# S5's input products in six turns with gate weights in column quarters, and RG-LRU's tail without a barrier

**Profiler page.** One profiled execution on the slowest core, in us unless ns is written; L12 is line 12 of the kernel. 1 busy time (PEld: TensorE's weight loads), 2 busy tenths in 40 slices (PEclk: granted clock), 3 DMA queues, 4 the chain that ended last, 5 costly groups with the idle time before them and its releaser, 6 DMA issues.

```text
span 3023.3 us, 48572 instructions; the slowest of 8 cores (3002.3 to 3023.3 us)
## 1 busy us (share of the span) xinstructions
PE 2840.7 (94%) x17778; PEld 1381.9 (46%) x17778; DVE 1476.2 (49%) x2743; ACT 1354.4 (45%) x2262; POOL 133.8 (4%) x207
## 2 busy tenths in 40 slices
PE   6899999999788799999999799999999999999997
PEld 3444444444233344444456444444444444444444
DVE  2655464654788535565578564311214564212225
ACT  4545344343999653344432125343335445333353
POOL 1000000000000000000013100000000000000000
PEclk8999999999899899999999899999999999999998
DMA  9205123132000613232024914113114004113002
GB/s 189 53 7 91 29 63 68 57 74 49 1 1 3 99 19 67 52 73 52 33 101 139 105 8 84 29 29 56 24 33 78 1 3 85 29 29 56 1 1 115
DMA packets 90509, 157.73 MB, mean 52 GB/s; under 512 B 28684, under 2 KB 33060, under 8 KB 88232
## 3 DMA queue, kind: packets, MB, share of 16 engines
q0 software_dynamic: 48576, 92.54, 19.2%
q1 hardware_dynamic: 41704, 62.09, 7.1%
HBM read 218.25 MB, written 28.88 MB: 82 GB/s over the span
## 4 chain that ended last, share of the span: by engine, by line
PE 81%; DVE 8%; issue 5%; ACT 4%; DMA 2%; POOL 0%; DVEq 0%; ACTq 0%; POOLq 0%; SPq 0%
PE ps L804 74%; PE ps L1170 2%; DMA W<-w_in_a 2%; DVE p_tab L1812 1%; PE ps L1209 1%; PE ps L1218 1%; DVE xn_l_t L1787 1%; PE ps L808 1%; DVE p_tt L1812 1%; DVE p_tab L1818 1%; DVE xc L2287 0%; PE ps L962 0%; PE ps L1184 0%; ACT L1338 0%; DVE p_tab L1815 0%
## 5 line engine op out<-in xcount | busy, mean ns | idle before, releaser
L804 PE MATMUL ps<-hb_l,W 128*128 128x512 bf16 (+1 forms) x5120 | 936.6, 343 | 23.1 <-DVE x L1799 18.9
L804 PE MATMUL ps<-xn_l_t,W 128*128 128x512 bf16 (+1 forms) x5120 | 943.0, 343 | 11.1 <-ACT rl L1405 4.7
L1799 DVE TENSOR_TENSOR x<-ps,x 128x512 f32<-128x512 f32 (+1 forms) x720 | 423.1, 597 | 1016.3 <-PE ps L804 1013.9
L1405 ACT ACTIVATE rl<-ps 128x512 f32<-128x512 f32 (+1 forms) x640 | 331.7, 518 | 931.5 <-PE ps L804 921.9
L804 PEld LDWEIGHTS ps<-hb_l,W 128*128 128x128 bf16 x5120 | 433.2, 98 | 513.2 <-issue 35.5
L804 PEld LDWEIGHTS ps<-xn_l_t,W 128*128 128x128 bf16 x5120 | 435.7, 98 | 500.0 <-issue 21.5
L1410 ACT ACTIVATE hb_l<-rl 128x512 bf16<-128x512 f32 (+1 forms) x640 | 355.1, 555 | 60.0 <-ACT rl L1405 1.5
L804 PE MATMUL ps<-xnT,W 128*128 128x512 bf16 (+1 forms) x1280 | 233.6, 343 | 8.1 <-ACT vg L1494 3.2
L1342 ACT ACTIVATE sq<-x 128x4096 bf16<-128x4096 f32 (+5 forms) x51 | 136.5, 2677 | 98.6 <-DVE x L1799 44.0
L804 PEld LDWEIGHTS ps<-xnT,W 128*128 128x128 bf16 x1280 | 108.4, 98 | 131.6 <-issue 12.6
L1787 DVE SCALAR_TENSOR_TENSOR xn_l_t<-x,gains,rs 128x512 bf16<-128x512 f32 (+1 forms) x160 | 92.8, 653 | 143.3 <-ACT rs L1356 143.3
(11 more groups left out here) (254 smaller groups left out, 2129.3 us busy)
## 6 DMA issues: line engine op xcount, KB each, us to landing
W<-w_ff POOLq DMA_DIRECT2D x64, 1024.0 KB, 12.8
xin<-xp SPq DMA_DIRECT2D x16, 512.0 KB, 6.7
W<-w_in_a POOLq DMA_DIRECT2D x8, 1024.0 KB, 14.3
t_scr<-p_tab SPq DMA_DIRECT2D x8, 1024.0 KB, 4.1
c_tab<-t_scr SPq DMA_DIRECT2D x8, 1024.0 KB, 7.5
y_p<-yo SPq DMA_DIRECT2D x16, 512.0 KB, 3.1
c_kc<-w_scr SPq DMA_DIRECT2D x8, 768.0 KB, 4.4
W<-w_out_a POOLq DMA_DIRECT2D x4, 1024.0 KB, 13.6
```

What stands on the lines that cost most here:

```text
L804: ins = pe.matmul(out, lhsT=l_, rhs=r_, start=(i == 0), stop=(i == n - 1))
L1405: act.activation(out=rl[:, :w], in_=ps[:, bk, :w], func=AF.Relu).then_inc(a_free, 1)
L1799: dve.tensor_tensor(x[:, oc, t0:t0 + w], ps[:, bk, :w], x[:, oc, t0:t0 + w], ALU.add).then_inc(d_free, 1)
```

**Starting point.**

| | before |
|---|---|
| median of 3 runs | 3028.92 us |
| profiled execution | 3024.34 us, span of its slowest core (core 1) 3023.3 us |
| spans of the eight cores | 3002.3 to 3023.3 us |
| mean granted TensorE clock | 0.976 to 0.982 |
| TensorE busy, core 1 | 2840.7 us (94%) |
| VectorE / ScalarE busy | 49% / 45% |
| RG-LRU's tail, core 1 | about 985 to 1053 us of the span |
| S5, core 1 | about 1528 to 1842 us, of which the gate part from 1724 |

**Task.**

```python
# layer 1: RG-LRU
gate, xb = split(h @ w_in); gate = gelu(gate)
xc = conv_b + sum(x_ext[:, k:k+T] * conv_w[k] for k in range(4))
r, i = sigmoid(xc @ w_a + b_a), sigmoid(xc @ w_x + b_x)        # per head of 64
a = exp(-8 * r * softplus(-lam)); bx = sqrt(1 - a*a) * (i * xc)
hs = scan(a, bx); x += (hs * gate) @ w_out
x += square(relu(rmsnorm(x) @ w1)) @ w2                        # "ffn1"
# layer 2: S5
u = h @ w_in
x_t = ab * x_(t-1) + bb @ u_t                                  # complex, 64 groups of 16 inputs, 64 states
y = re(c @ x_t) + d_skip * u
g = gelu(y); o_a, o_b = split(g @ w_glu); x += o_a * sigmoid(o_b)
```

**Patch.** In S5 the input products of groups 3 to 7 are made in turns 0 to 5, with 3, 3, 3, 3, 4 and 4 tiles of 512 (tile 4 goes with tile 3 of its group). The feeding products come ahead of them in the turn. In `y_chunk` four banks of input parts are filled ahead of the wait for the states. The first gate block is loaded in four column quarters, at POOL's turns 1, 2, 4 and 6, and the second at turn 6. The gate products that start in the last turn are four, not three, and one of the second block starts there too. In RG-LRU the MLP's first norm is the tail's fifth norm: squares, root and scaling are cut in pieces between the steps, the output products of tile 3 are in two halves around the MLP's first products, and the state rows leave earlier. The barrier after RG-LRU is gone, the S5 parameters are loaded ahead of it, and the squares of tile 1 are made in the tail.

```diff
+U_REST = [(c, t) for c in range(3, 8) for t in ([2, 0, 1, 3] if c == 7 else [0, 1, 2, 3])]
+U_TURN, _k = [], 0
+for _n in (3, 3, 3, 3, 4, 4, 0, 0):
+    U_TURN.append([])
+    for _c, _t in U_REST[_k:_k + _n]:
+        U_TURN[-1] += [(_c, _t), (_c, 4)] if _t == 3 else [(_c, _t)]
+    _k += _n
...
+            if k == 24:
+
+                pool.wait_ge(a_full, s5_a("u", 7, 1))
...
+    def pool_glu_quarter(n):
+
+        src = wblocks[23].rearrange("(kc p) f -> p kc f", p=128)
+        cols = slice(256 * n, 256 * n + 256)
+        pool.wait_ge(a_full, s5_a("u", 2 * n + 1, 4))
+        pool.dma_start(out=W[:, 0, :, cols], in_=src[:, :, cols]).then_inc(s_wg if n < 2 else s_w[3], 16)
...
         for c in range(8):
-            if c == 5:
-                pool_weights(23, 25)
+            if c in (1, 2, 4):
+                pool_glu_quarter({1: 0, 2: 1, 4: 2}[c])
+            if c == 6:
+                pool_weights(24, 25)
+                pool_glu_quarter(3)
...
-        sp.wait_ge(ry_free, rg_out(3, 7) + 2)
+        sp.wait_ge(ry_free, rg_out(2, 6) + 2)
         sp.dma_start(out=O["conv_s"], in_=r_stin[0][:48, :]).then_inc(s_rdma, 16)
         sp.dma_start(out=O["conv_p"], in_=r_stin[0][48:51, :]).then_inc(s_rdma, 16)
-        sp.wait_ge(ry_free, rg_out(3, 7) + 4)
+        sp.wait_ge(s_yb, RG + 1)
+        sp_prep_loads()
+        sp.wait_ge(ry_free, rg_out(3, 7) + 2)
...
-            norm(M0["ffn1"], 512)
-            out(3, 0, 8)
             pe.wait_ge(s_co, 1)
             turned([(lambda c: r_rows[:, c, :], 128, 51)])
+            out(2, 7, 8)
+            out(3, 0, 4)
 
             W1 = w_ready(wb0 + 3)
             pe.wait_ge(s_xn, M0["ffn1"] + 1)
             for fc in range(4):
                 bk = A.fill()
                 acc(ps[:, bk, :], [(W1[:, kc, fc * 128:(fc + 1) * 128], f_xn[1][0][:, kc, :]) for kc in range(8)], a_full)
+            out(3, 4, 8)
+            norm(M0["ffn1"] + 1, 512)
             pe.wait_ge(s_ho, 1)
             turned([(lambda c: r_hs_o[:, c, :], 128, 17)])
             out(4, 0, 8)
-            pe.drain().then_inc(s_stage, 1)
+            pe.sem_inc(s_stage, 1)
...
+                for js in js_[:4]:
+                    inputs_part(js)
+                pe.wait_ge(s_sp, c + 1)
+                for n_, js in enumerate(js_):
+                    if n_ >= 4:
+                        inputs_part(js)
+                    state_part(bks[n_], js)
...
             for c in range(8):
-                if c < 5:
-                    for t in U_TILES[c + 3]:
-                        u_part(c + 3, t)
                 if 0 < c < 7:
                     v_chunk(c + 1)
+                for cu, t in U_TURN[c]:
+                    u_part(cu, t)
                 if c == 7:
 
+                    pe.wait_ge(s_wg, 32)
                     Wa_ = w_ready(wb0 + 1)
-                    banks = [Dr.fill() for m in range(3)]
-                    for oc in range(3):
+                    banks = [Dr.fill() for m in range(4)]
+                    for oc in range(4):
                         gate_a(Wa_, 0, oc, banks[oc], 0, 6)
...
+            Wb_ = w_ready(wb0 + 2)
+            b_bank = A.fill()
+            gate_a(Wb_, 0, 0, b_bank, 0, 7)
             pe.wait_ge(a_free, s5_a("y", 7))
-            for oc in range(3):
+            gate_a(Wa_, 0, 0, banks[0], 7, 8).then_inc(d_full, 1)
+            gate_a(Wb_, 0, 0, b_bank, 7, 8).then_inc(a_full, 1)
+            for oc in range(1, 4):
                 gate_a(Wa_, 0, oc, banks[oc], 7, 8).then_inc(d_full, 1)
...
-                if k == RG - 1:
-
-                    norm_sq(*TILES[0])
-                if q < 3 and t < 3:
-                    norm_sq(*TILES[t + 2], 3 * q, min(3 * q + 3, 8))
-            act.drain().then_inc(s_stage, 1)
+                if q < 3 and t < 4:
+                    norm_sq(*TILES[0 if t == 3 else t + 2], 3 * q, min(3 * q + 3, 8))
+
+            norm_sq(*TILES[1])
+            act.sem_inc(s_stage, 1)
...
             gated_input(RG)
-            sums(3, 0, 4)
-            first_norm("ffn1")
-            sums(3, 4, 8)
-            states_out(0, 51)
+            norm_part(5, 2, 4)
+            sums(3, 0, 1)
+            norm_part(5, 4, 6)
+            sums(3, 1, 2)
+            norm_part(5, 6, 8)
+            sums(3, 2, 4)
             scan_input(RG)
             scans(RG)
+            sums(3, 4, 8)
             states_out(1, 17)
             sums(4, 0, 8)
-            dve.drain().then_inc(s_stage, 1)
+            dve.sem_inc(s_stage, 1)
```

More of the change, by code:

```diff
@@ L86, in chunk_at @@
     return None
-U_TILES = {c: [2, 3, 0, 1, 4] if c == 7 else [0, 1, 2, 3, 4] for c in range(8)}
-S5_JOBS = [("u", 0, 0), ("u", 0, 1), ("u", 1, 0), ("u", 1, 1), ("norm", 3), ("u", 0, 2), ("norm", 4), ("u", 1, 2),
+U_REST = [(c, t) for c in range(3, 8) for t in ([2, 0, 1, 3] if c == 7 else [0, 1, 2, 3])]
[5 more added lines that the diff above has]
+    _k += _n
+S5_JOBS = [("u", 0, 0), ("u", 0, 1), ("norm", 3), ("u", 1, 0), ("u", 1, 1), ("norm", 4), ("u", 0, 2), ("u", 1, 2),
            ("u", 0, 3), ("u", 0, 4), ("v", 0), ("x0", 0), ("x0", 1), ("u", 1, 3), ("u", 1, 4)]
-S5_JOBS += [("u", 2, t) for t in U_TILES[2]] + [("v", 1)]
+S5_JOBS += [("u", 2, t) for t in range(5)] + [("v", 1)]
 for _c in range(8):
-    if _c < 5:
-        S5_JOBS += [("u", _c + 3, t) for t in U_TILES[_c + 3]]
     if _c > 0 and _c < 7:
         S5_JOBS += [("v", _c + 1)]
+    S5_JOBS += [("u", *_j) for _j in U_TURN[_c]]
     S5_JOBS += [("y", _c)]
@@ L129, in rg_a @@
         before = 2 * RG + 1 + 2 * min(k + 1, RG) + (k == RG) if k >= RG - 1 else rg_a("x", k + 1) - A0["mix1"] + 2
-        norms = 5 if k >= RG - 1 else 0
+        norms = 5 + (k == RG) if k >= RG - 1 else 0
     return A0["mix1"] + before + norms
@@ L207, in build @@
     s_stage = sem("s_stage")
+    s_wg = sem("s_wg")
     s_sq, s_rs, s_xn = sem("s_sq"), sem("s_rs"), sem("s_xn")
@@ L355, in rg_out @@
     def rg_out(t, oc):
-        return 4 + 8 * t + oc + 1 + (4 if t == 4 else 0)
+        return 4 + 8 * t + oc + 1 + (2 if 8 * t + oc >= 23 else 0) + (2 if t == 4 else 0)
     w_scr = nc.dram_tensor("w_scr", [8, 128, 5120], BF16, kind="Internal").ap()
@@ L512, in pool_weights @@
             elif k >= 4:
-                s, v = block_read({14: 12, 23: 22, 24: 22, 26: 23}.get(k, k - 4))
+                s, v = block_read({14: 12, 24: 21, 26: 23}.get(k, k - 4))
                 pool.wait_ge(s, v)
+            if k == 24:
+                pool.wait_ge(a_full, s5_a("u", 7, 1))
             if k == 25:
@@ L655, in sp_ffn, with sp_prep_loads @@
         sp.sem_inc(s_stage, 1)
[L657 to L662, removed]
+    def sp_prep_loads():
         small(sp, p_dtr[:], I["log_dt"][0].rearrange("(k g2) -> k g2", g2=2), s_pl)
@@ L666, in sp_prep @@
         sp.dma_start(out=p_raw[:8, 3, :], in_=I["d_skip"][0].rearrange("(c p) -> c p", p=128)).then_inc(s_pl, 16)
+    def sp_prep(l):
+        if l == 0:
+            sp.wait_ge(s_y, 17)
+            sp_prep_loads()
         for c in range(4 * l, 4 * l + 4):
@@ L870, in ffn @@
             st, wb0 = "ffn%d" % l, 11 * l + 3
[L871 to L875, removed]
+            assert A.k == A0[st] + (1 if l == 2 else 6) and Dr.k == D0[st]
             def ff1(n):
@@ L887, in ff1 @@
                                         for kc in range(8)], a_full)
-                    if q == 0 and t < 4 and fc == (4 if l == 1 and t == 0 else 3):
+                    if q == 0 and t < 4 and fc == 3:
                         norm(M0[st] + t + 1, TILES[t + 1][1])
@@ L911, in ffn @@
                 pe.wait_ge(s_h, 160 * l + 8 * n + 8)
+                if l == 1 and n == 0:
+                    pe.wait_ge(ri_free, rg_ri("i", RG))
+                    pe.wait_ge(ry_free, rg_out(4, 7))
                 out_proj(TILES[t][1], W2, f_hb[l][n % 2], 0, 4)
@@ L1113, in rg @@
                 t, q = divmod(k, 4)
-                if q == 3 and t < 3:
-                    norm(M0[st] + t + 2, TILES[t + 2][1])
+                if q == 3:
+                    norm(M0[st] + t + 2, 512 if t == 3 else TILES[t + 2][1])
                 if t > 0:
@@ L1121, in rg @@
                 r_part(k + 1)
-                if t > 0:
+                if t > 0 and k < RG - 1:
                     out(t - 1, 2 * q + 1, 2 * q + 2)
@@ L1201, in y_chunk, with inputs_part @@
                 pe.wait_ge(s_wt[c % 2], 16 * (c // 2 + 1))
-                for js in ((7, 6), (5, 4), (3,), (2,), (1,), (0,)):
+                js_ = ((7, 6), (5, 4), (3,), (2,), (1,), (0,))
+                bks = []
+                def inputs_part(js):
                     bk = A.fill()
+                    bks.append(bk)
                     n = NB if len(js) == 2 else NBS
@@ L1211, in y_chunk, with state_part @@
                             first = False
-                    if js[0] == 7:
-                        pe.wait_ge(s_sp, c + 1)
+                def state_part(bk, js):
                     for j in js:
@@ L1229, in y_chunk @@
                     ins.then_inc(a_full, 1)
```

(55 more changed lines are left out.)

**Effect.** Faster: a run takes 0.65% less time than it did.

| | before | changed |
|---|---|---|
| executions compared | 3028.92 and 3024.43 us | 3006.53, 3007.32 and 3007.57 us |
| ratio, 95% interval | | 0.9935 [0.9907, 0.9964] |
| spans of the eight cores, profiled execution | 3002.3 to 3023.3 us | 2993.4 to 3006.5 us |
| median of those spans | 3007.8 us | 2997.8 us |

The changed kernel is 0.65% or 20 us faster, within 2%; its median is 3007.32 us. The metric, the slowest core, gains about 19 us; the median core of the profiled executions only 10 us. Over all executions compared in this document, on several chips, the median core took 3007.8 to 3019.2 us before (median 3012.3) and 2997.8 to 3002.3 us changed (median 2998.9), so it may gain a little more than 10 us.

The account below looks back on a forecast made before the run. TensorE was taken to bound the kernel, so only its idle and slow stretches could be won back: 11 (tail) + 8 (turns) + 5 (weights) = 24 us off 3029, or 3005 us, 8 times in 10 between 2993 and 3022.

Parts of the forecast that it names:

- The wrong step: S5's end: core 1's 9.61 us stand read as instruction loading behind 4 MB of gate weights; quarters win 5 us.
- The turns: S5: with 3 or 4 input tiles a turn, five early turns give 2 us each; 8 of 10 us counted.
- The tail: RG-LRU's tail: spread norm pieces, no barrier and earlier parameter loads remove 10.4 us; with the clock 11 us.
- three waits: RG-LRU's tail: TensorE waits 3.39 us for VectorE, 4.72 us for ScalarE, 2.25 us for a parameter; 10.4 us go.
- the clock: RG-LRU's tail: about 1 us more won from a clock that no longer falls.
- The other side: S5: quarters crowd every turn's tables and products, eating the 24 us and more, for 3035 us; no separate chance given.
- six times 3 us and 10 us: S5, slower case: a turn waits 3 us six times; the gate stage starts 10 us late for its second weights.

**Why the total came out near although one step of the prediction was wrong.**

**The main cause of the outcome.** The change took 14.0 us out of RG-LRU's tail, the MLP behind it and S5's start, and 6.4 us out of S5's turns 0 to 6 (medians over the cores), and S5's last turn and gate part gave back 9.7 us (150.3 against 140.6 us). What gave them back is a stand of TensorE behind the stores of the S5 prompt state, which SyncE issues at the end of the last scan, one packet for each 4 bytes. With these stores held back in the changed kernel, until the ninth bank of gate products was done, the last turn fell from 35.6 to 16.8 us and the median span of the cores from 2997.8 to 2977.7 us. With the MLP's weights held back instead it fell to 29.2 us.

**What was shown of it, and what stays open.** In the changed kernel stores and MLP weights start at 1676.2 us on core 1, the moment at which TensorE begins the last turn's output products, which run through instructions faster than the gate part does (16 products in 0.6 us, against 8 in 1.7 us); TensorE then stood still 14.01 us. That the stores cause it was shown by moving them. That TensorE waits for its instructions is read from the trace: beside the stores, on the eight cores, no packet of instructions came for 27.7 to 38.7 us, and TensorE went on 2.2 to 3.0 us after the one that ended this; with the stores held back 13.2 to 15.9 us lay between the same two packets. Why the packets are held up so long is open, and so is why the change made the stand longer. Before, on core 1, the stores began 2.7 us after the same products, hardly later than now:

```profile
1695.38 1.80 PE L1209 MATMUL ps<-c_u,c_kc 128*128 128x256 bf16 x15
1698.07 0.39 SPq L752 DMA_DIRECT2D sre_p<-c_Xp  x1
```

But there the stand fell on the first gate product, with the turn's products done, and three of eight cores had one above 3 us, the longest 9.61 us; on the other five a packet of instructions got through within 7.1 us of the start of the stores. In the changed kernel none got through on any core within 20 us; the stand falls inside the turn and all eight have one, of 8.5 to 17.6 us. No run changed the order of the products alone. With only the tail's half of the change, and S5's order as before, four cores stood 8.2 to 16.4 us, so the new order is not needed for a long stand. By the Trainium skill, "DMA: Bandwidth & Descriptors", section "Issuing engines are not separate DMA queues", transfers of all issuing engines run on the same 16 DMA engines and interleave; the trace agrees: the weights of POOL's queue landed in 43.3 us beside SyncE's stores and in 12.4 us without them. By the Trainium skill, the same page, section "Rules for kernel authors", a non-contiguous last dimension becomes one descriptor per element; the trace agrees, with 3893 packets for 0.02 MB.

**The wrong step.** The prediction had seen the stand of 9.61 us on the slowest core before, took it for instruction loading "behind 4 MB of gate weights", and counted 5 us for moving half of them forward in column quarters. That it was instruction loading fits the packets; what held it up was wrong. The stores were at fault, not the gate weights. With the stores alone moved in the kernel before, and the gate weights untouched, no core had a wait without a releaser above 2.9 us in the last turn or at the first gate products; with the quarters undone in the changed kernel it took 3000.4 to 3001.6 us, ratio 0.9928 [0.9906, 0.9949], no worse than with them. Nor does the change move half of the weights forward: three quarters of the first block, 1.5 of 4 MB, come at turns 1, 2 and 4, and the other 2.5 MB at turn 6, one turn later than before. The row that was used, a DMA share of 1.03, was from 1663 to 1682 us, some 30 us ahead of the stand; the rows up to the stand's end had to be read, with their packets: on that core, from 1690 to 1722 us, 17 GB/s on average, 4115 packets for 0.02 MB, and no packet of instructions. Where 5 us less were forecast, S5's last turn and gate part took 9.7 us more on the median core, and 4.1 us more on the slowest.

**The turns.** Forecast was 8 us from sharing out the input products, since TensorE set the early turns and VectorE the late ones. The mechanism was right, and the size was 6.4 us. A turn takes 16.2 to 17.6 us with three long input tiles and 18.2 to 18.7 us with four (medians over the cores), against 18.9 us with a whole group before; VectorE is busy 16.9 of 18 us on core 1.

**The tail.** Forecast was 11 us from three waits (3.39, 4.72 and 2.25 us) and the clock. With the tail's part alone the stretch was 10.1 us shorter, 538.2 against 548.3 us, and the kernel took 3009.1 us (median), ratio 0.9925 [0.9888, 0.9962]. The three waits did go, but the sum came out by terms that weren't in it: a new wait of 4.89 us for the last step's gated state, and 2.6 us less of smaller waits, so that on core 1 of the changed kernel the waits fell by 8.1 us, not 10.4; the rest of the stretch's gain isn't waits. What else was missed is S5's new start: the wait of 2.8 us for the norm of tile 3 went to nothing, and the changed kernel has 3.9 us less there. The prediction didn't price this part of the diff.

**The other side.** The forecast of 3035 us, with the quarters crowding the loads of every turn, did not come: TensorE's idle time without a releaser in turns 0 to 6 was 5.3 to 7.4 us a core before and 3.1 to 9.2 us after, and the tables landed in 5.4 us (median, slowest core) against 7.5 us. Its own terms, six times 3 us and 10 us, add up to 3033 us, not 3035.

**Why the total was near.** The prediction said 3005 us with 2993 to 3022; measured were 3007.3 us (median). The gain of the median core was 10 us, not 24. The slowest core, which is what counts, changed by 16.8 us in the profiled executions: -10.7 from RG-LRU's tail to S5's start, -9.0 in turns 0 to 6, +17.7 in the last turn, -13.6 in the gate part, since before the slowest core had the longest stand there, and -1.2 elsewhere. That the metric came within 3 us is partly luck: the weights' 5 us were not there, S5's start brought 4 us that had not been counted, and on the slowest cores the stand moved rather than came new (+17.7 and -13.6).

**What to carry to other kernels.**

When an engine stands still with nothing in the profile that releases it, look at the DMA rows of those very microseconds: a full share at a few GB/s (1 GB/s here) came from tiny packets, and the first suspect is the transfer that started just ahead, however few bytes it has; moving it alone tells. In this kernel a store of scattered 4-byte elements did less harm when it started among few, long instructions than at the moment when its data was ready; and after a change of the order around such a store its waits have to be read again. Read the gain on the median core as well as on the slowest: here it was 10 against 17 us, since the slowest core before was the one with the longest stand.

**What the runs showed of the hardware.**

- Two stores of 16 KB each, in 4-byte elements, kept all 16 DMA engines full for tens of microseconds (landing after 38.4 and 64.5 us) and made a transfer of 1 MB take 43.3 us instead of 12.4 us.
- The stand differs much between the cores of one execution: before, 9.61 us at the first gate products on one core and none there on five. With the stores late the last turn took 15.9 to 18.2 us over the cores, in the changed kernel 30.2 to 41.2 us.
- Instructions come in packets of 16 KB on a queue of their own (q8). Beside the stores 27.7 to 38.7 us lay between two of them, with the stores later 13.2 to 15.9 us in the same place, and TensorE went on 2.2 to 3.0 us after the late one started.
- In the stand the granted clock was 0.50, the lower level, and the seven products behind it took 3.15 us on core 1, where at the higher level eight take 1.89 us.
